# Order of the first transfers, and a tenth weight place, in a two-layer hybrid encoder kernel

**Profiler page.** The page is one execution under the profiler, slowest core; times in us unless marked ns, Lnnn a source line. Parts: engine busy times, 40 slices in busy tenths (PEclk is TensorE's granted clock), DMA queues, the critical chain, the costliest instruction groups (busy, mean ns, idle before and its releaser), DMA issues.

```text
span 2495.6 us, 49928 instructions; the slowest of 8 cores (2486.7 to 2495.6 us)
## 1 busy us (share of the span) xinstructions
PE 2386.1 (96%) x15872; PEld 1537.3 (62%) x15872; DVE 1827.9 (73%) x3723; ACT 1313.3 (53%) x2417; POOL 350.0 (14%) x526
## 2 busy tenths in 40 slices
PE   2999998999999999999999999999999999999997
PEld 0556665666666666666665666656666566666665
DVE  4688768986778877887678855787666885588757
ACT  4434545895433564797443333478633333458844
POOL 0110003001201001210311000210021100131011
PEclk9999999999999999999999999999999999999999
DMA  9647864583427773476393745246415274534411
GB/s 258 119 75 156 184 137 74 122 203 61 77 52 136 174 165 77 86 140 116 89 189 78 132 68 94 53 72 97 69 18 102 40 131 68 106 61 80 78 27 69
DMA packets 79439, 257.67 MB, mean 103 GB/s; under 512 B 9040, under 2 KB 21328, under 8 KB 79184
## 3 DMA queue, kind: packets, MB, share of 16 engines
q0 software_dynamic: 46944, 170.41, 40.9%
q1 hardware_dynamic: 32240, 84.07, 10.5%
HBM read 416.39 MB, written 8.46 MB: 170 GB/s over the span
## 4 chain that ended last, share of the span: by engine, by line
PE 68%; DVE 13%; issue 9%; ACT 5%; DMA 2%; SPq 1%; POOL 1%; DVEq 1%; ACTq 0%; POOLq 0%
PE PS L481 68%; DVE segs L926 4%; ACT segs L707 3%; DVE xT L923 2%; DVE big L926 1%; DVE xT L926 1%; SPq L1423 1%; DMA xT<-xs 1%; DMA wsl<-wstream 1%; DVE stat L1032 1%; ACT L707 1%; DVE rows L923 1%; ACT rows L707 1%; DVEq L274 1%; DVE lns L923 1%
## 5 line engine op out<-in xcount | busy, mean ns | idle before, releaser
L481 PE MATMUL PS<-hT,wsl 128*128 128x362 bf16 (+9 forms) x9312 | 1471.0, 312 | 65.0 <-ACT hT L707 48.9
L481 PEld LDWEIGHTS PS<-hT,wsl 128*128 128x128 bf16 x9312 | 904.3, 98 | 542.6 <-issue 82.4
L481 PE MATMUL PS<-big,wsl 128*128 128x298 bf16 (+6 forms) x3264 | 520.9, 311 | 0.0
L481 PEld LDWEIGHTS PS<-big,wsl 128*128 128x128 bf16 x3264 | 319.3, 98 | 164.2 <-issue 0.8
L1365 POOL DMA_DIRECT2D wsl<-wstream x278 | 152.0, 549 | 1316.1 <-PE PS L481 1228.2
L926 DVE SCALAR_TENSOR_TENSOR segs<-segs,vecs_s 128x362 f32<-128x362 f32 (+5 forms) x528 | 305.4, 578 | 36.7 <-ACT segs L707 3.4
L707 ACT ACTIVATE segs<-PS,vecs_s 128x364 f32<-128x364 f32 (+14 forms) x456 | 247.5, 543 | 140.4 <-PE PS L481 117.9
L926 DVE SCALAR_TENSOR_TENSOR big<-PS,vecs_s,segs 128x362 bf16<-128x362 f32 (+13 forms) x444 | 253.9, 578 | 88.8 <-PE PS L481 70.0
L707 ACT ACTIVATE segs<-segs,vecs_s 128x298 f32<-128x298 f32 (+5 forms) x528 | 295.8, 579 | 41.2 <-DVE segs L926 18.4
L707 ACT ACTIVATE segs<-PS,hb 128x362 f32<-128x362 f32 (+6 forms) x288 | 156.4, 550 | 290.7 <-PE PS L481 259.1
L926 DVE SCALAR_TENSOR_TENSOR segs<-segs,PS 128x362 f32<-128x362 f32 (+6 forms) x288 | 148.0, 516 | 152.8 <-PE PS L481 106.8
(11 more groups left out here) (95 smaller groups left out, 1674.7 us busy)
## 6 DMA issues: line engine op xcount, KB each, us to landing
wsl<-wstream POOLq DMA_DIRECT2D x278, 512.0 KB, 8.0
rows<-wada SPq DMA_DIRECT2D x83, 512.0 KB, 6.0
rows<-wstream POOLq DMA_DIRECT2D x46, 512.0 KB, 7.3
big<-wada SPq DMA_DIRECT2D x13, 512.0 KB, 21.3
rows<-xs SPq DMA_DIRECT2D x8, 576.0 KB, 4.3
rows<-wpool SPq DMA_DIRECT2D x8, 512.0 KB, 14.5
xT<-xs SPq DMA_DIRECT2D x2, 1448.0 KB, 32.1
rows<-bv SPq DMA_DIRECT2D x4, 512.0 KB, 7.6
```

What stands on the lines that cost most here:

```text
L481: return p.e.matmul(out, lhsT, rhs, start=start, stop=stop)
```

**Timings so far.**

| what | value |
|---|---|
| median of 3 runs | 2501.26 us (2497.89 to 2855.31) |
| profiled execution, its own time | 2497.14 us |
| span of its slowest core (core 6) | 2495.6 us |
| TensorE busy | 2386.1 us (96%) |
| VectorE busy | 1827.9 us (73%) |
| ScalarE busy | 1313.3 us (53%) |
| GpSimd busy | 350.0 us (14%) |
| granted TensorE clock, mean of core 6 | 0.994 |

**Task.**

```python
for l in range(DEPTH):                                   # 2
    ada = (silu(c) @ w_ada[l] + b_ada[l])[:, None, :]    # w_ada (1024, 6144)
    sh1, sc1, gt1, sh2, sc2, gt2 = jnp.split(ada, 6, axis=-1)
    h = x * (1.0 + sc1) + sh1
    z = h @ w_in[l] + b_in[l]                            # 1024 -> 9216
    zb, zc, zx, zu, zv, zp, zg = jnp.split(z, split_points, axis=-1)
    y_a = (zb * causal_dwconv(zc * zx, conv_a[l])) @ w_a_out[l]
    y_b = spatial_gating(gelu(zu), gelu(zv), ...) @ w_b_out[l]
    y_c = multiscale_pool(zp, w_pool[l], pool_scale[l])
    g_a, g_b, g_c = jnp.split(sigmoid(zg), 3, axis=-1)
    x = layer_norm(ALPHA * x + gt1 * ((g_a * y_a + g_b * y_b + g_c * y_c) @ w_o[l]), ...)
    h = x * (1.0 + sc2) + sh2
    up_a, up_g = jnp.split(h @ w_up[l] + b_up[l], 2, axis=-1)    # 2 * 2816
    f = gelu(causal_dwconv(up_a, conv_ffn[l]) + conv_ffn_b[l]) * up_g
    x = layer_norm(ALPHA * x + gt2 * (f @ w_down[l]), ...)
```

**Change tried.** The first input part is issued ahead of chunk 8, the vectors ahead of chunk 6, and the other input parts follow the chunks, the third and fourth behind the landing of weight slot 3. Weight slots 1 and 2 wait for the landing of chunk 13 (before: for nothing), slots 3 and 4 for the second input part (before: the first), and slots 5 to 9 for the third (as before). Scale and shift are derived channel by channel between the chunks' products; ScalarE's first activations come between the chunks' sums (channel chunks 0 to 4 right behind the sums of chunks 11 to 15, then 5), and VectorE makes 6 and 7. Slot 9 of each pass goes to a place of its own in `big`, which in the first pass is free when the sums of chunks 7 and 8 are done, and in later passes when the previous pass's last down projection is done; the other slots go round the nine places without it. PE_START is the start of the model clock by which the builder orders each engine's instructions.

```diff
-PE_START = 48.0
+PE_START = 42.0
+SPARE = NW + NROW
+H0_SPLIT = 6
@@ slot_places
-            p = min(wide if i >= WIDE_AT + 6 else early if i >= WIDE_AT else allowed_mix, key=lambda q: stamp[q])
+            p = SPARE if i == 9 else min(wide if i >= WIDE_AT + 6 else early if i >= WIDE_AT else allowed_mix, key=lambda q: stamp[q])
@@ build_program
+        spare = big[:, 8 * TT + 6 * ROWE:8 * TT + 6 * ROWE + SLOT]
@@ h_ready
+                elif s == 0 and k >= H0_SPLIT:
+                    e.wait_ge("h0v", s, k)
@@ scalar_program, start
                     a.e.activation(out=w, in_=w, func=AF.Identity, bias=0.0, scale=1.0, accum_out=ada[:, 0, k:k + 1]).then_inc(*log.sig("asum", 0, k))
-                for c in range(8):
+                    if i >= 11:
+                        h0(0, i - 11)
+                for c in range(5, H0_SPLIT):
                     h0(0, c)
@@ vector_program, start
+            def first_scale(c):
+                v.wait_ge("vecs")
+                v.wait_ge("asum", 0, c)
+                stt(der[:, 0, 0, c:c + 1], ada[:, 0, 8 + c:9 + c], 1.0, V(0, V_BADA + 8 + c), ALU.add, ALU.add)
+                tt(der[:, 0, 1, c:c + 1], ada[:, 0, c:c + 1], V(0, V_BADA + c), ALU.add).then_inc(*log.sig("der0", c))
...
                     tt(w, w, crow[:], ALU.mult).then_inc(*log.sig("dot", 0, k))
-                v.wait_ge("vecs")
-                for c in range(8):
-                    v.wait_ge("asum", 0, c)
-                    stt(der[:, 0, 0, c:c + 1], ada[:, 0, 8 + c:9 + c], 1.0, V(0, V_BADA + 8 + c), ALU.add, ALU.add)
-                    tt(der[:, 0, 1, c:c + 1], ada[:, 0, c:c + 1], V(0, V_BADA + c), ALU.add).then_inc(*log.sig("der0", c))
+                    if i >= 9:
+                        first_scale(i - 9)
+                first_scale(7)
+                for c in range(H0_SPLIT, 8):
+                    lo, hi = XB[0]
+                    v.wait_ge("x0_0")
+                    v.wait_ge("der0", c)
+                    ts(hT[:, c, lo:hi], xT[:, c, lo:hi], der[:, 0, 0, c:c + 1], ALU.mult, der[:, 0, 1, c:c + 1], ALU.add).then_inc(*log.sig("h0v", 0, c))
@@ gpsimd_program, load
-                if p >= NW:
+                if p == SPARE:
+                    if is_own(l, run):
+                        for n in range(7, 9):
+                            g.wait_ge("asum", 0, FIRST_ADA[n])
+                    else:
+                        g.wait_ge("dn", *ORDER[ORDER.index((l, run)) - 1], 7, 2)
+                elif p >= NW:
...
-                if is_own(l, run) and 3 <= i < 10:
-                    g.wait_ge("x0_0" if i < 5 else "x0_2")
+                if is_own(l, run) and 1 <= i < 3:
+                    g.wait_ge("ada0_13")
+                elif is_own(l, run) and 3 <= i < 10:
+                    g.wait_ge("x0_1" if i < 5 else "x0_2")
@@ sync_program
+            def first_x(s):
+                lo, hi = XB[s]
+                d.e.dma_start(out=xT[:, :, lo:hi], in_=xs[:, :, lo:hi]).then_inc(*log.land("x0_%d" % s))
...
                 for i, k in enumerate(FIRST_ADA):
+                    if i == 6:
+                        d.e.dma_start(out=vecs[:], in_=vecs_d).then_inc(*log.land("vecs"))
+                    if i == 8:
+                        first_x(0)
                     d.e.dma_start(out=first_row(i), in_=wada_d[0, k]).then_inc(*log.land("ada0_%d" % i))
-                    if i == 12:
-                        d.e.dma_start(out=vecs[:], in_=vecs_d).then_inc(*log.land("vecs"))
-                for s, (lo, hi) in enumerate(XB):
-                    d.e.dma_start(out=xT[:, :, lo:hi], in_=xs[:, :, lo:hi]).then_inc(*log.land("x0_%d" % s))
-                    if s == 0:
-                        d.e.dma_start(out=mask[:], in_=mask_d).then_inc(*log.land("mask"))
+                d.e.dma_start(out=mask[:], in_=mask_d).then_inc(*log.land("mask"))
+                first_x(1)
+                d.wait_ge("w%d" % PLACE[0, 0, 3], 0, 0, 3)
+                first_x(2)
+                first_x(3)
```

More of the change, by code:

```diff
@@ L170, in slot_places @@
     allowed_mix = list(range(NW))
-    stamp = {p: p - 100 for p in range(NW + NROW)}
+    stamp = {p: p - 100 for p in range(SPARE + 1)}
     held = {}
-    loads = {p: 0 for p in range(NW + NROW)}
+    loads = {p: 0 for p in range(SPARE + 1)}
     place, nth, before = {}, {}, {}
@@ L418, in slot @@
             p = PLACE[l, run, i]
+            if p == SPARE:
+                return spare
             ap = wsl[:, p, :] if p < NW else rows[:, p - NW, 0:SLOT // 2]
@@ L1373, in loads @@
                             t = max(t, T(*slot_done(*was)) + 0.05)
-                        if PLACE[l, run, i] >= NW:
+                        if PLACE[l, run, i] == SPARE:
+                            if not is_own(l, run):
+                                t = max(t, T("dn", *ORDER[ORDER.index((l, run)) - 1], 7, 2) + 0.05)
+                        elif PLACE[l, run, i] >= NW:
                             r = PLACE[l, run, i] - NW
```

**Effect.** Change in run time: -0.16%.

The changed kernel took 2495.15 us (median of 20 runs) against 2501.86 us before; the ratio of the compared executions is 0.9984, with a 95% interval of 0.9977 to 0.9991: 4 us faster, a third of the 12 us forecast. Executions in which a die ran at a much lower granted clock are left out of the comparisons; a slightly lower clock on some cores, which is not left out, raises the ratio of the first run without the hold on input part 3 (in all its executions) and widens the intervals of the two runs beside it.

A forecast was written before the change was run, and what follows sets the result against it. The prediction took TensorE, busy in 96% of the span, to bound the kernel. Its terms, 6 + 4.2 + 2.7 - 1 = 12 us, brought 2501 us to 2489 us, range 2481 to 2498 us.

The forecast's parts named there:

- an earlier start: Ahead of the first matmul: fewer weight slots and moved scaling bring it from 48.91 to 43 us, saving 6 us.
- slot 10: First pass: slot 9 no longer waits for slot 0's place until 86 us, so TensorE's wait before slot 10 shrinks; 4.2 us.
- slot 16: Later slots move one place forward, so most of TensorE's 2.72 us wait before 167.23 us goes; 2.7 us saved.
- new waits: At the front, input parts and slots following one another in single file cost about 1 us.
- two slots, 6.8 us: Two of three 512 KB weight slots, 3.4 us each, leave the front ahead of the first matmul.
- The rival to the prediction: Three later passes: slot 9 loads late, holding up the weight queue, some 8 us each, 24 us, 2513 us; no separate chance.

The follow-up runs named there:

- the first run without the hold on input part 3: The changed kernel with input parts 3 and 4 no longer waiting for weight slot 3; ratio to the kernel before 1.0058 (1.0036 to 1.0081), not usable.
- the two runs beside it: On the same chip: the changed kernel unaltered, 0.9996, and with half of each of the 16 first chunks left out, 0.9975, both against the kernel before.
- the place alone: The kernel before with only the tenth weight place (for slot 9), its buffer and waits added; 2496.8 us, ratio 0.9978 to the kernel before.
- the front alone: The changed kernel without the tenth weight place, keeping the new first transfers, first activations and model clock start; 2503.0 us, ratio 1.0004 to the kernel before.

**Why the prediction was only a third right.**

The prediction summed 6 us for an earlier start, 4.2 us for slot 10, 2.7 us for slot 16 and minus 1 us for new waits, 12 us in all. The measured gain is 4 us (ratio 0.9984, 0.9977 to 0.9991).

**Main cause.** The whole gain comes from the tenth weight place: with the place alone the kernel took 0.9978 of the time before (0.9969 to 0.9988), with the new front alone 1.0004 (0.9994 to 1.0014). The front's 6 us vanished ahead of the v stage, where TensorE needs the transfers that had been moved behind the first matmul: the first matmul came 10.2 us earlier, and the way from it to the v stage grew from 47.2 to 58.5 us (means of the cores).

A part of that is one wait: input part 3 was held until weight slot 3 had landed. That made a chain of landings (part 2, slot 3 after 7.00 us, part 3 after 8.68 us, slot 5 after 7.87 us) in which the transfer engines stood partly idle, and TensorE waited at its end. With that one wait taken out, on another chip, the kernel took 0.9960 of the time before (0.9947 to 0.9974), and the way to the v stage 55.9 us. The remaining 8.7 us over the 47.2 us before stay without the hold too: about 4 us pass between the first and the fifth matmul (6.7 us, and 2.4 us before), and in the rest TensorE waits 2.2 to 4.1 us for weight slots while the transfer engines are full (shares of 0.97 to 1.04 from 50 to 80 us on all cores).

**The start, 6 us: right where it was read, and lost 30 us later.** The first matmul came at 39 us, four of them spread up to 44 us. At the fifth, core 5 after the change stood at 45.70 us; core 6 before stood there at 51.35 us: 5.65 us gained. At the v stage the two stand at 97.70 and 96.27 us. Core 6 before had no wait between its first matmul and the v stage:

```profile
48.91 47.53 PE L481 MATMUL PS<-hT,wsl 128*128 128x384 bf16 x288 [48.91 <-ACT hT L707]
96.27 3.62 PE L481 MATMUL PS<-wsl,hT 128*128 128x512 bf16 x16
```

So 7.1 us were lost between: 5.6 us in waits (0.57 + 0.95 + 4.07), the rest in rate: 136 matmuls behind the last wait took 20.11 us there and 18.46 us on core 1. The granted clock of core 5 was 0.93 and 0.90 on average from 70 to 90 us and 0.50 from 79 to 81 us, so TensorE ran a few microseconds at its lower level, 1.2 GHz, after it had stood 4.07 us. On core 1, which had stood 3.72 us, it stayed at 1.00, and so it did from 70 to 90 us before the change.

**The step that failed: 6 us for the earlier start, with only "about 1 us of new waits, since input parts and slots now follow one another in single file" against it.** The single file was seen, but its 1 us was set without a working. In a chain each link costs its time from issue to landing, here 7.0 to 8.7 us, three times over. The new waits of TensorE ahead of the v stage came to 5.6 us on core 5 and to 3.2 to 7.0 us over the cores. And the chain's third input part was wanted by two: by slot 5's condition and by ScalarE, which stood 5.43 us for it in program order. With slot 5 alone released ScalarE stood 8.81 us, TensorE 4.33 us behind it, and the kernel took 0.9991 of the time before (0.9980 to 1.0002).

By the Trainium skill, page "DMA: Bandwidth & Descriptors", section "Anatomy of one DMA — SWDGE (gpsimd) path", a transfer from GpSimd costs about 2 us fixed, mostly for completion, plus its bytes at 436 GB/s. For 512 KB that makes an estimate of 3.2 us. This trace shows 7.00 and 7.87 us for the linked slots, which are converted from f32 on the way; the measurement decides.

**Moving is not removing.** The prediction counted two slots, 6.8 us, as leaving the front. They left the part ahead of the first matmul, but TensorE needs them before the v stage, and the bytes to 140 us are the same (15.05 MB in the other queue). Where transfers were really left out (half of each of the 16 chunks, 4.2 MB, with their products and sums; 13 us at the queue's 316 GB/s), the v stage came 8.5 us earlier than in the changed kernel on another chip, and on the same chip the lowest time fell by 9.4 us. The Trainium skill says of this, on the page "DMA: Bandwidth & Descriptors" under "Issuing engines are not separate DMA queues", that transfers run on the same 16 engines whichever engine started them; the trace is in keeping with it: the two queues together fill the 16 engines, with shares of 0.99 to 1.04 on core 5 from 50 to 80 us once nothing is held back.

**Slot 10 and slot 16, 6.9 us: right, and partly given back.** From the v stage to the bias matmuls the changed kernel needs 73.5 us, before 80.0 us: 6.5 us saved. But by the third channel group of the u stage 4.2 us are gone again, in waits of TensorE for VectorE (0.60, 1.91 and 1.58 us on core 5, against 0.39 us on core 6 before):

```profile
182.86 0.47 PE L481 MATMUL PS<-wsT_s,big 128*128 128x128 bf16 x3 [0.39 <-DVE big L926]
```

Where TensorE waits for slot 16, before and with the front alone, it waits for VectorE for 0.4 to 2.0 us from 95 to 190 us, over all cores; where it doesn't, in the changed kernel and with the place alone, for 2.6 to 5.6 us. So VectorE, which works off the short convolution there, seems to have used the wait for slot 16 to catch up. The prediction asked which wait ends at this point, and not which one stands right behind it. With the place alone the two terms gave 5.5 us in the time of the slowest core (0.9978), but 3.6 us in the mean of the eight cores; the rest came from the two cores of a pair ending closer together (5.4 us apart instead of 9.2), which the prediction didn't consider.

**The rival to the prediction,** that slot 9 holds up the weight queue in the later passes (24 us), didn't occur: in the changed kernel all waits of TensorE for weight slots, 3.2 to 5.1 us on a core, lie in the first pass ahead of 81 us.

What stays open: whether the front without the hold beats the place alone. Their intervals (0.9947 to 0.9974, and 0.9969 to 0.9988) overlap, and they ran on different chips. The mean of the eight spans speaks for it: against the kernel before on its own chip it is 7.0 us shorter without the hold, and 3.6 us shorter with the place alone. How the loss ahead of the v stage divides between the hold and the full transfer engines rests on one profiled execution each, on different chips.

**What to carry to other kernels.**

A transfer that waits for the landing of another costs its whole time from issue to landing (here 7.0 to 8.7 us), not its share of bandwidth; count the links up to the first point where the compute engine needs the last of them, and look for stretches where the transfer engines stand while such a chain runs. A reordered front gains only what TensorE doesn't need soon after, so follow its transfers to the end of the stretch that they bound and not to the first matmul. Before a wait is booked as a gain, look which engine had used it to catch up.

**What the hardware showed beside that.**

In the profile of the kernel before and in the first of the changed kernel, one core of every neighbouring pair (0 and 1, 2 and 3, and so on) ended 6.5 to 8.8 us after the other, and which of the two it was differed between executions. How far the two end apart depends on the kernel: 9.2 us on average before, 11.1 us with the front alone and 5.4 us with the place alone, all on one chip, and on another 9.5 us before and 4.8 us without the hold on input part 3. Part of it could be read: after the change core 5 waited 3.38 us for VectorE near 235 us, and its VectorE had stood 2.63 us for a conditioning row to land ahead of 218.6 us; core 1, its VectorE not kept by such a row, waited 0.64 us there. Why the pair divides so wasn't tested.
